# Splitting probabilities and values of the sparse prompt attention into high and low parts

### What does this kernel compute?

```python
s = einsum('btkgd,btjkd->btkgj', qg, ksel) * DHC ** -0.5
s = where(isfinite(top), s, -inf)
p = softmax(s, axis=-1)
o = einsum('btkgj,btjkd->btkgd', p, vsel)
```

### Which lines change?

Probabilities and values are each split into a high part, rounded to the format of the fast product, and a low part (the rest). `cp_values` makes three products for each chunk: high values by high probabilities, low values by high probabilities, high values by low probabilities. Each product covers both heads of the pair, 256 columns, in one instruction.

- ScalarE makes the high values once (128x1024, ahead of the first keys' copies), VectorE the low values once, in place, behind the first `cs_copy`.
- ScalarE's copies of the transposed probabilities write the high part and count in `pt_high`. VectorE subtracts it from the same PSUM bank (`cp_low`) and only then is the bank counted as emptied. `cp_low(j)` stands in VectorE's order where before only the turn was counted.
- `cp_values` starts on `pt_high` and waits for the low parts ahead of its last i + 1 products.

```diff
-        PT2C = spare[:, 2048:3072].rearrange("p (c q) -> p c q", q=128)
+        PT2H = spare_r[:, 2048:3072].rearrange("p (c q) -> p c q", q=128)
+        PT2L = arena_r[:, 1088:2112].rearrange("p (c q) -> p c q", q=128)
+        VH = arena_r[:, 11008:12032].rearrange("p (c v) -> p c v", c=4)
+        VL = arena_r[:, 9728:10752].rearrange("p (c v) -> p c v", c=4)
...
 def cp_probs(j):
...
-                    tr_unit("A", [(c * 128, PW[1 + j % 2][:, e * 512 + c * 128:e * 512 + c * 128 + 128]) for c in range(i + 1)])
+                    tr_unit("D", [(c * 128, PW[1 + j % 2][:, e * 512 + c * 128:e * 512 + c * 128 + 128]) for c in range(i + 1)])
...
             def cp_values(j, turned, owed=False):
                 i, hp = jobs[j]
+                both = PAIR_OUT.rearrange("p (e q) -> p e q", e=2)
+                g = slice(2 * hp // 4 * 128, 2 * hp // 4 * 128 + 128)
+                pe.wait_ge(handoff["pt_high"], 2 * j + 2)
+                if not j:
+                    pe.wait_ge(handoff["v_split"], 2)
+                for c in range(i + 1):
+                    for e, v in enumerate((VH, VL)):
+                        ins = mm(both, v[:, c, g], PT2H[:, c:c + 5:4, :], start=c == 0 and e == 0, stop=False)
+                        if owed and c == 0 and e == 0:
+                            ins.then_inc(c_free, 1)
                 wait_tr(turned)
-                for e in range(2):
-                    g = (2 * hp + e) // 4
-                    for c in range(i + 1):
-                        ins = mm(PAIR_OUT[:, e * 128:e * 128 + 128], v_tm[:, c, g * 128:g * 128 + 128], PT2C[:, 4 * e + c, :],
-                                 start=c == 0, stop=c == i)
-                        if owed and e == 0 and c == 0:
-                            ins.then_inc(c_free, 1)
+                for c in range(i + 1):
+                    ins = mm(both, VH[:, c, g], PT2L[:, c:c + 5:4, :], start=False, stop=c == i)
                 ins.then_inc(handoff["p_out"], 1)
...
 # ScalarE
             def cp_turned(j):
                 i, hp = JOBS_CP[j]
                 for e in range(2):
-                    tr_copy("A", PT2C[:, 4 * e:4 * e + i + 1, :],
-                            view=lambda t: t[:, 0:(i + 1) * 128].rearrange("p (c q) -> p c q", c=i + 1))
+                    n = tj.add("D")
+                    act.wait_ge(tr_done, n + 1)
+                    fn(PT2H[:, 4 * e:4 * e + i + 1, :], tbank(tj.at[n])[:, 0:(i + 1) * 128].rearrange("p (c q) -> p c q", c=i + 1),
+                       ACT.Copy).then_inc(handoff["pt_high"], 1)
...
+            fn(VH, L["v_c"][:, 0:4, :], ACT.Copy).then_inc(handoff["v_split"], 1)
             for bb in range(2):
                 cs_keys(bb, range(2), "AA")
...
 # VectorE
+            def cp_low(j):
+                i, hp = JOBS_CP[j]
+                for e in range(2):
+                    t = tr("D")[:, 0:(i + 1) * 128].rearrange("p (c q) -> p c q", c=i + 1)
+                    dve.wait_ge(handoff["pt_high"], 2 * j + e + 1)
+                    v_.tensor_tensor(PT2L[:, 4 * e:4 * e + i + 1, :], t, plain(PT2H[:, 4 * e:4 * e + i + 1, :]), ALU.subtract)\
+                        .then_inc(tr_dve, 1)
...
                 cs_copy(p)
-                for _ in range(2):
-                    tr("A")
+                if not p:
+                    dve.wait_ge(stores, 16 * stored["v"])
+                    dve.wait_ge(handoff["v_split"], 1)
+                    v_.tensor_tensor(VL, L["v_c"][:, 0:4, :], plain(VH), ALU.subtract).then_inc(handoff["v_split"], 1)
+                cp_low(a)
                 if more:
                     cs_keys(1, range(1), "DA")
                 cp_normal(a + 1)
...
-                for _ in range(2):
-                    tr("A")
+                cp_low(a + 1)
...
-                for _ in range(2):
-                    tr("A")
+                cp_low(a + 2)
                 cp_normal(a + 3)
                 cp_copy(a + 2)
-                for _ in range(2):
-                    tr("A")
+                cp_low(a + 3)
                 if more:
                     cs_max(p + 1)
```

More of the change, by code:

```diff
@@ L427, in build @@
         hrs_ready = sem("hrs_ready")
-        phase = {e: sem(f"phase_{e}") for e in ("pe", "act", "dve")}
+        phase = {e: sem(f"phase_{e}") for e in ("act", "dve")}
         dve_step = sem("dve_step")
@@ L435, in build @@
         handoff = {k: sem(k) for k in ("lam_in", "lam_e", "decay_d", "decay_e", "qk_ready", "qk_used", "f_ready", "logf",
-                                       "relu_done", "relu_used", "isc_done", "silu_done", "prod_done", "act_hi", "rest_done", "h_hi", "o_raw", "o_hi",
+                                       "relu_done", "relu_used", "isc_done", "silu_done", "prod_done", "act_hi", "rest_done", "h_hi", "pt_high", "o_hi",
                                        "sq_done", "od_ready", "onorm_done", "gate_done", "wz_ready", "diff_sq", "diff_hi", "diff_lo", "kv_stored",
-                                       "gates", "kd_ready", "eq_ready", "v_ready", "vz_ready", "s0_used", "s_dec", "att_ready", "states",
+                                       "gates", "kd_ready", "eq_ready", "v_ready", "v_split", "vz_ready", "s0_used", "s_dec", "att_ready", "states",
                                        "mem_sq", "mem_mean", "mem_root", "mem_rstd", "isc_out", "rows_added", "q_ready", "qz_ready", "cross_open",
@@ L2642, in _ @@
             store(O["dsa_v_s"].rearrange("b t h d -> (b t) (h d)"), L["v_c"][0:64, 4, :])
+            stored["v"] = S["stores"]
             copies("xv1", COLS[0:2], columns("v"), mem_rs, end=first_slot["c_out"])
```

### Where does the old version spend its time?

One profiled execution on the slowest core, in us unless ns is written; L12 is line 12 of the kernel. 1 busy time (PEld: TensorE's weight loads), 2 busy tenths in 40 slices (PEclk: granted clock), 3 DMA queues, 4 the chain that ended last, 5 costly groups with the idle time before them and its releaser, 6 DMA issues.

```text
span 2046.6 us, 37328 instructions
## 1 busy us (share of the span) xinstructions
PE 2009.0 (98%) x15235; PEld 1831.8 (90%) x15235; DVE 1212.0 (59%) x2017; ACT 704.7 (34%) x1101; POOL 290.7 (14%) x275
## 2 busy tenths in 40 slices
PE   9999999999999999999999999999999999999998
PEld 7767898789989999999998587679989999999998
DVE  5478478766354766336645799774454666525653
ACT  5344435523323222212234435443332322212223
POOL 1022004522001000000003457321000100000000
PEclk9999999999999999999999999999999999999999
DMA  6478223523642222222224325633453222222222
GB/s 217 142 263 313 92 83 110 180 78 128 233 149 83 83 83 83 83 82 84 78 78 137 97 85 185 216 113 114 155 187 127 83 83 86 91 82 80 86 69 77
DMA packets 221597, 249.66 MB, mean 122 GB/s; under 512 B 18562, under 2 KB 175500, under 8 KB 221222
## 3 DMA queue, kind: packets, MB, share of 16 engines
q1 hardware_dynamic: 200614, 200.27, 30.7%
q0 software_dynamic: 9872, 28.65, 4.2%
q10 hardware_dynamic: 10940, 18.35, 2.7%
HBM read 234.15 MB, written 13.00 MB: 121 GB/s over the span
## 4 chain that ended last, share of the span: by engine, by line
PE 91%; DVE 4%; ACT 2%; issue 1%; DMA 1%; PEld 1%; PEldq 0%; SPq 0%; ACTq 0%; DVEq 0%
PE PS L951 59%; PE PS L929 9%; PE PS L1017 6%; PE PS L1437 1%; PE PS L1455 1%; PE PS L1673 1%; PE PS L1814 1%; PE PS L1466 1%; DVE stat L2909 1%; PE PS L1111 1%; PE PS L1478 1%; PE PS L1136 1%; PE PS L1297 1%; PE PS L1795 1%; PE PS L1267 1%
## 5 line engine op out<-in xcount | busy, mean ns | idle before, releaser
L951 PE MATMUL PS<-xr_r,WH 128*128 128x256 f32 (+1 forms) x1920 | 569.3, 297 | 0.0
L951 PE MATMUL PS<-hT_r,WH 128*128 128x320 f32 (+1 forms) x1856 | 551.0, 297 | 0.0
L951 PE MATMUL PS<-hT_r,W_r 128*128 128x320 f32 (+1 forms) x1856 | 549.3, 296 | 0.0
L2732 DVE TENSOR_TENSOR W_r<-W,WH 128x1024 fp32r<-128x1024 f32 (+1 forms) x219 | 286.4, 1331 | 317.3 <-ACT WH L1966 316.9
L951 PE MATMUL PS<-arena_r,WH 128*128 128x320 f32 (+1 forms) x1840 | 419.3, 296 | 0.0
L1966 ACT ACTIVATE WH<-W 128x1024 fp32r<-128x1024 f32 (+1 forms) x262 | 266.5, 1034 | 430.2 <-PE PS L951 294.4
L951 PEld LDWEIGHTS PS<-xr_r,WH 128*128 128x128 f32 x1920 | 364.5, 190 | 0.7 <-issue 0.7
L951 PEld LDWEIGHTS PS<-hT_r,WH 128*128 128x128 f32 x1856 | 352.5, 190 | 0.0
L951 PEld LDWEIGHTS PS<-hT_r,W_r 128*128 128x128 f32 x1856 | 352.4, 190 | 0.0
L951 PEld LDWEIGHTS PS<-arena_r,WH 128*128 128x128 f32 x1840 | 312.1, 190 | 0.1
L951 PE MATMUL PS<-arena_r,W_r 128*128 128x320 f32 (+1 forms) x664 | 196.5, 296 | 0.0
(11 more groups left out here) (491 smaller groups left out, 3146.4 us busy)
## 6 DMA issues: line engine op xcount, KB each, us to landing
W<-in_w_ffn_in SPq DMA_DIRECT2D x176, 256.0 KB, 3.3
W<-in_w_ffn_out SPq DMA_DIRECT2D x40, 512.0 KB, 3.4
W<-in_w_in_ab SPq DMA_DIRECT2D x28, 512.0 KB, 3.7
C<-in_cache_mem_k SPq DMA_DIRECT2D x10, 1024.0 KB, 9.1
C<-in_cache_diff_k POOLq DMA_DIRECT2D x32, 256.0 KB, 4.8
C<-in_cache_diff_k SPq DMA_DIRECT2D x32, 256.0 KB, 3.9
W<-in_w_xk SPq DMA_DIRECT2D x16, 512.0 KB, 3.5
W<-in_w_xv SPq DMA_DIRECT2D x16, 512.0 KB, 3.7
```

The source lines that it names most:

```text
L951: ins = mm(o, w[:, k, c * 128:c * 128 + 128], v(k0 + k)[:, t0:t1], start=opens and first and k == 0 and e == 0, stop=last and k == nk - 1 ...
L2732: v_.tensor_tensor(slot_view(WL, NW, n), slot_view(W, NW, n), plain(slot_view(WH, NV, n)), ALU.subtract).then_inc(lo_done, 1)
```

### How fast was the old version?

| | us |
|---|---|
| median of three runs | 2047.66 (2045.71 to 2047.97) |
| the profiled execution's own time | 2048.24 |
| its span | 2046.6 |
| TensorE busy in the span | 2009.0 |
| VectorE busy in the span | 1212.0 |
| ScalarE busy in the span | 704.7 |

### What was expected?

TensorE bounds the kernel, busy 2009.0 of 2046.6 us. Delays of +6.8, less 2.9 for products, plus 0.8 for switches, less 0.1 for small waits, gave +4.6: 2052.3 us against the median, range 2047.0 to 2056.5.

### Did it help?

New time over old: 1.0025, so close to no change.

The change makes the kernel slower: 2052.03 us, median of 8 runs (2049.16 to 2057.12), against 2047.49 for 8 runs of the kernel before (2045.71 to 2048.50). The ratio is 1.0025, 95% interval 1.0013 to 1.0036, so 4.54 us. The forecast was 2052.3 us and +4.6. All comparisons here are between fast runs, which leaves out one run of 4634.84 us of the kernel "banks free early".

What follows compares the result with a forecast made beforehand.

Steps and rivals of the forecast that it cites:

- Products: TensorE's values products: three of 256 columns replace four records a chunk, saving 86 to 89 ns, 3.6 us over 40 chunks.
- Switches: Sixteen jobs go from float32 to rounded products on TensorE; each switch costs 0.06 us, 1.0 us in all.
- Start: ScalarE's high values' copy goes ahead of the first keys' copy with no gap to hold it: +1.05 us.
- Job 0: Low values and first low part free the bank late, so TensorE's second keys' unit stands 0.64 us.
- Jobs 1, 5, 9: cp_max(2) stands ahead of the first low part, so the second keys' unit waits for its bank: 0.6 us each, 1.8 total.
- Boundaries: Between rounds two low parts go ahead of cs_max on VectorE, delaying the keys: 0.4 us each, 1.2 us for three.
- Last round: Normalizing job 13 waits for job 12's low parts on VectorE; job 14's product starts 1.9 us late, +2.1 us in all.
- other waits: TensorE comes a little later to its old small waits (0.24 us for p_copied), which take up 0.1 us.
- The low parts hide: Rival: VectorE reaches low parts some 0.6 us earlier, leaving only start and products: -1.6 us, 2046.1 us; chance 0.14.
- Low parts dearer: Rival: a low part holds VectorE 0.69 us, not 0.61, adding 1.1 to 3 us: 2053.4 to 2056 us; chance 0.15.
- The split operand is slow: Rival: probabilities read as two 128-column blocks run at two cycles a column, +12 us, near 2064 us; chance 0.04.
- the wait for keys in round 2: Sign expected in the profile after: TensorE's wait for the next keys in round 2 still near 1.9 us.

Runs made afterwards that it cites:

- banks free early: The changed kernel with low parts subtracted from the high part in SBUF (zeros), ScalarE's copy alone emptying the PSUM banks: stage 100.67 us, ratio 1.0020.
- the copy alone: The kernel before plus only ScalarE's copy making the high values, ahead of the first keys' copies, read by nothing: stage 101.06 us, ratio 1.0006.
- all reordered: The changed kernel with values split later, cs_max ahead of cp_low at boundaries, and last-round normalizing ahead of low parts: stage 98.81 us, ratio 1.0013.
- the order alone: The changed kernel with normalizing of jobs 13 and 14 moved ahead of the low parts of jobs 12 and 13: stage 103.45 us, ratio 1.0020.
- two products: The changed kernel without low parts of probabilities, two products a chunk, no subtraction per job, values split later: stage 92.63 us, 2041.92 us, ratio 0.9965.

### Why was the prediction right, point by point?

- **Products, -3.6: right.** 0.09 us a chunk, and the split operand is not slow.
- **Switches, +1.0: wrong, 0.** Job 4's 2.33 us leaves no room for one. The 0.08 of the earlier trace rows belongs to something else; one row of another stage was not a price.
- **Start, +1.05: right.** 0.94 in each of six profiles with the whole split at this place, 0.97 with the copy alone.
- **Job 0, +0.64: right in kind.** 0.45 in the first profile (19.78 less 19.33), 0.17 and nothing where the keys came later. With all reordered, where they were never late, TensorE stood 0.61 us at this place.
- **Jobs 1, 5, 9, +0.6 each: right at the place (0.66), wrong as a price.** Taking the wait away gave back 0.2 a round (banks free early), because VectorE's chain to `cp_copy` ends only a little earlier.
- **Boundaries, +0.4 each.** `cs_max` is 0.39 late, as said; at the keys' transposes 0.25 of it arrives (1343.79 - 1341.23 = 2.56 us against 2.31). Putting `cs_max` first did not recover it.
- **A round in all: +0.24 measured.** My terms give 0.6 + 0.4 + 4 x 0.06 - 10 x 0.089 = +0.35.
- **Last round, +2.1: right, a little small.** With its products and switches my terms come to +1.95; +2.36 was measured in both profiles, and 1.67 of it went with the order alone. Against the 3.75 us by which this execution is ahead, job 14's product is 1382.87 - 1378.49 = 4.4 late in the stage's time; less the 2.2 of start, round 0, rounds and keys, 2.2 of it is the last round's, where I had 1.9.
- **Sum.** Start 0.94, round 0's extra 0.45, three rounds 0.72, keys 0.10, last 2.36: +4.57, the stage's 4.59. Too high in my sum were the boundaries (3 x 0.15), job 0 (0.2) and the start (0.1); the rounds' 12 switches (0.7) were not there at all. Too low were small waits at three more places of each round (0.2 a round, 0.7), the last round (0.4), the bank waits (3 x 0.06) and the keys (0.1), and I had taken off 0.1 for other waits. These cancel: the mechanism is right, but the total is nearer than its terms deserve, and that is luck.
- **Rivals.** *The low parts hide* falls: without them the stage is 96.33, with them 102. *Low parts dearer* falls too: they hold VectorE for 0.60, not 0.69. The Trainium skill (VectorE: DVE Perf Modes, The DRAIN you can't avoid) says that the next operation starts only when the pipe is empty, but adds that one that is not held starts earlier. This trace agrees with the addition: two low parts from 1303.32 last 1.28 us, and the copy behind them starts at 1304.52, 0.08 before they end. *The split operand is slow* falls as well: 0.12 us a product, not 0.22.
- **Signs.** One of those that I named did not come: the wait for keys in round 2 was 0.91 us, not near 1.9, and 1.35 in round 1.

Open: why the keys come earlier or later from one execution to the next (waits of 0 to 4.0 us in kernels that differ little there; 2.6 and 2.5 in the two profiles of the change), which is as large as most terms here.

### What carries over to other kernels?

Before splitting an operand for faster products, look at what makes the low part: here 120 fast products saved 3.6 us of TensorE and 32 small subtractions on an engine that was 60% busy cost about 6, mostly because instructions that TensorE and ScalarE awaited stood behind them in that engine's order. A wait is worth what the next late thing leaves of it: removing 0.66 us of waits gave 0.2. And compare stages between landmarks that both kernels have, not spans: here the spans differed by 0.9 us and the stage by 4.6.

### What did the runs show of the hardware?

- Twice, a wait of TensorE of about 2 us for keys (2.04 and 1.94) was followed by some 3 us at 1.2 GHz, at a price of 1.5 us; behind waits of 1.90 and 1.35 us the clock stayed at 2.4 GHz. In the kernel with two products it fell behind two waits of 1.18 and 0.82 us close together, at a price of 1.6. What a late load costs can so jump by more than its own length.
- The kernel before had a stretch at 1.2 GHz between 1125 and 1135 us although TensorE was busy for 4.50 of the 5 us ahead of it. The kernel after had none there in one profile and had it in the other: it comes and goes with the execution, and moves a span by over 3 us.
